# Query, gate and forget weights in a new order at the head of a decoder layer

**Profiler page.** One profiled execution on the slowest core, in us unless ns is written; L12 is line 12 of the kernel. 1 busy time (PEld: TensorE's weight loads), 2 busy tenths in 40 slices (PEclk: granted clock), 3 DMA queues, 4 the chain that ended last, 5 costly groups with the idle time before them and its releaser, 6 DMA issues.

```text
span 855.2 us, 8514 instructions; the slowest of 8 cores (851.4 to 855.2 us)
## 1 busy us (share of the span) xinstructions
PE 629.9 (74%) x3727; PEld 245.1 (29%) x3727; DVE 74.0 (9%) x146; ACT 66.8 (8%) x129; POOL 2.8 (0%) x14
## 2 busy tenths in 40 slices
PE   4999999999878865875556666656656566668886
PEld 1664777699221211610001000100000010002332
DVE  2100056113011100100000000000000000000000
ACT  3100023121021000100010000000000000000000
POOL 1000000000000000000000000000000000000000
PEclk9988787889856577876556555555555555557999
DMA  8999999998999999999999999999999999999996
GB/s 282 349 348 343 332 343 343 342 328 274 329 346 347 349 328 342 345 349 323 343 349 345 331 343 346 348 332 340 348 346 337 340 341 343 339 333 347 343 331 229
DMA packets 42109, 286.41 MB, mean 335 GB/s; under 512 B 4746, under 2 KB 6355, under 8 KB 10452
## 3 DMA queue, kind: packets, MB, share of 16 engines
q1 hardware_dynamic: 41386, 285.41, 97.9%
q10 hardware_dynamic: 688, 0.47, 0.2%
HBM read 285.34 MB, written 0.26 MB: 334 GB/s over the span
## 4 chain that ended last, share of the span: by engine, by line
DMA 81%; PE 15%; DVE 1%; SPq 1%; issue 1%; ACT 0%; DVEq 0%
DMA ring<-in_w_gu 23%; DMA ring<-in_w_down 16%; DMA ring<-in_w_gu_last 10%; DMA ring<-in_w_cq 6%; DMA ring<-in_w_ck 6%; DMA ring<-in_w_co 6%; PE bank L396 5%; DMA ring<-in_w_q 4%; DMA ring<-in_w_gz 4%; PE bank L467 3%; DMA ring<-in_w_f 3%; PE bank L383 3%; DMA ring<-in_w_out 3%; PE bank L523 2%; PE bank L374 1%; DMA ring<-in_w_cv 1%
## 5 line engine op out<-in xcount | busy, mean ns | idle before, releaser
L670 PE MATMUL bank<-ring,early 128*32 128x512 f32 (+1 forms) x768 | 163.6, 947 | 99.2 <-DMA ring<-in_w_gu 71.9
L367 PE MATMUL bank<-ring,early 128*32 128x512 f32 x600 | 117.5, 877 | 59.9 <-DMA ring<-in_w_down 34.2
L670 PEld LDWEIGHTS bank<-ring,early 128*32 128x32 f32 x768 | 19.4, 138 | 240.2 <-DMA ring<-in_w_gu 166.7
L467 PE MATMUL bank<-h_t,ring 128*128 128x256 f32 x256 | 70.3, 443 | 2.5 <-DMA ring<-in_w_f 2.5
L467 PEld LDWEIGHTS bank<-h_t,ring 128*128 128x128 f32 x256 | 56.7, 224 | 16.5 <-DMA ring<-in_w_f 4.3
L367 PEld LDWEIGHTS bank<-ring,early 128*32 128x32 f32 x600 | 14.7, 129 | 146.9 <-DMA ring<-in_w_down 70.7
L396 PE MATMUL bank<-att_t,rows 128*128 128x128 f32 x320 | 40.9, 295 | 1.1 <-DVE att_t L961 0.6
L396 PEld LDWEIGHTS bank<-att_t,rows 128*128 128x128 f32 x320 | 40.3, 210 | 1.8 <-DVE att_t L961 0.8
L374 PE MATMUL bank<-ring,early 128*32 128x512 f32 x128 | 22.7, 796 | 19.1 <-DMA ring<-in_w_ck 18.4
L677 PE MATMUL bank<-ones,consts 128*128 128x256 f32 x132 | 34.7, 399 | 0.0
L677 PEld LDWEIGHTS bank<-ones,consts 128*128 128x128 f32 x132 | 23.5, 191 | 21.6 <-issue 19.3
(11 more groups left out here) (148 smaller groups left out, 297.7 us busy)
## 6 DMA issues: line engine op xcount, KB each, us to landing
ring<-in_w_gu SPq DMA_DIRECT2D x64, 1024.0 KB, 12.2
ring<-in_w_down SPq DMA_DIRECT2D x43, 1024.0 KB, 12.0
ring<-in_w_gu_last SPq DMA_DIRECT2D x32, 768.0 KB, 11.7
ring<-in_w_q SPq DMA_DIRECT2D x16, 1024.0 KB, 12.6
ring<-in_w_cq SPq DMA_DIRECT2D x16, 1024.0 KB, 12.0
ring<-in_w_ck SPq DMA_DIRECT2D x16, 1024.0 KB, 12.1
ring<-in_w_cv SPq DMA_DIRECT2D x16, 1024.0 KB, 12.1
ring<-in_w_co SPq DMA_DIRECT2D x16, 1024.0 KB, 12.2
```

The costliest lines, as they stand in the source:

```text
L367: mm = nc.tensor.matmul(tile(to, j), operand, w[:, j * NB:(j + 1) * NB], start=first, stop=last)
L467: mm = nc.tensor.matmul(big[1 + h % 2][:, 0:SEQ], w[:, c * P:(c + 1) * P], h_t[:, c, :], start=c == 0, stop=c == DC - 1)
L670: mm = nc.tensor.matmul(tile(to[half], k, width), op_t[:, i, OWN * j:OWN * (j + 1)], w[:, k * width:(k + 1) * width], start=c == 0, stop=c ...
```

**Timings so far.**

| what | value |
|---|---|
| time, median of 2 runs | 857.79 us (855.27 to 860.31) |
| profiled execution: its own time | 856.95 us |
| span of its slowest core, number 5 | 855.2 us (all cores 851.4 to 855.2) |
| granted TensorE clock by core | 0.694 to 0.727, core 5 0.694 |
| TensorE matmul busy | 629.9 us (74%) |
| VectorE, ScalarE busy | 74.0 us, 66.8 us |
| moved by the DMA queues | 286.41 MB, mean 335 GB/s |
| rate of most slices of the span | 340 to 349 GB/s |
| chain that ended last | DMA 81%, PE 15% |
| query granules (line 367, operand h_t), 16 of them | 17.7 us busy |

**Computes.**

```python
D_MODEL = 2048; SEQ = 256; D_FF = 5632         # float32, one layer
h = rmsnorm(x, g[0])
proj = h @ w_in[l]                              # 2048 x 7168
aq, ak, av, fz, iv, qz, gz = jnp.split(proj, split_idx, axis=-1)
attn = dilated_attention(aq, ak, av, rel_bias)  # 8 heads of 128
hg = hgrn2(fz, iv, qz, gz, lb_all[l], hg_norm[l])
#   f = sigmoid(fz), decays by cumulated log f, queries silu(qz), values iv,
#   output normed, times hg_gain, times silu(gz)
mix = jnp.concatenate([attn, hg], axis=-1) @ w_out[l]
x = x + rmsnorm(mix, g[1])
# then cross-attention into 256 memory rows, and a SwiGLU FFN
```

**Patch.** The order of the 32 granules of this stage. Before, each head has its queries, one gate granule and its forget granule (4, 5, 5, 5, 5, 4, 2 and 2 granules). After, each head has four: three light ones and the forget granule. Heads 0 to 3 take three of queries, heads 4 and 5 two of queries and one of gate, heads 6 and 7 three of gate. The stream of transfers and TensorE's program follow the same tables. The positions from `G_K` on are the same as before.

```diff
-Q_BY_HEAD = (2, 3, 3, 3, 3, 2, 0, 0)
-G_Q = [sum(Q_BY_HEAD[:h]) + 2 * h + n for h in range(HEADS) for n in range(Q_BY_HEAD[h])]
-G_GATE = [2 * h + sum(Q_BY_HEAD[:h + 1]) for h in range(HEADS)]
-G_F = [g + 1 for g in G_GATE]
+Q_BY_HEAD = (3, 3, 3, 3, 2, 2, 0, 0)
+GATES_BY_HEAD = (0, 0, 0, 0, 1, 1, 3, 3)
+G_HEAD = [sum(Q_BY_HEAD[:h]) + sum(GATES_BY_HEAD[:h]) + h for h in range(HEADS)]
+G_Q = [G_HEAD[h] + n for h in range(HEADS) for n in range(Q_BY_HEAD[h])]
+G_GATE = [G_HEAD[h] + Q_BY_HEAD[h] + n for h in range(HEADS) for n in range(GATES_BY_HEAD[h])]
+G_F = [G_HEAD[h] + Q_BY_HEAD[h] + GATES_BY_HEAD[h] for h in range(HEADS)]
...
         for h, count in enumerate(Q_BY_HEAD):
             stream += [d["w_q"][c] for c in range(sum(Q_BY_HEAD[:h]), sum(Q_BY_HEAD[:h + 1]))]
-            stream += [d["w_gz"][h], d["w_f"][h]]
+            stream += [d["w_gz"][c] for c in range(sum(GATES_BY_HEAD[:h]), sum(GATES_BY_HEAD[:h + 1]))]
+            stream += [d["w_f"][h]]
...
-            def output_gate(h):
-
-                w = granule(G_GATE[h])
+            def output_gate(k):
+
+                w = granule(G_GATE[k])
                 for i in range(2):
-                    c = 2 * h + i
+                    c = 2 * k + i
...
-                output_gate(h)
+                for k in range(sum(GATES_BY_HEAD[:h]), sum(GATES_BY_HEAD[:h + 1])):
+                    output_gate(k)
                 w = granule(G_F[h])
```

**Outcome.** Run time stayed within half a per cent, down by 0.21%.

| | before | after |
|---|---|---|
| median time | 857.55 us (855.23 to 860.31, 41 executions) | 855.61 us (854.73 to 857.92, 42 executions) |
| ratio | | 0.9979, 95% interval 0.9974 to 0.9985 |
| profiled execution, spans of the cores | 851.4 to 855.2 us | 849.6 to 853.8 us |

The change is worth 1.8 us (1.3 to 2.2 us by the interval). The prediction was 855.5 us, 2.3 us less than before.

What follows compares the result with a forecast made beforehand. The prediction took the kernel to be bound by its transfers, 286 MB at about 345 GB/s. Taking back 2.3 us of a 3.6 us queue stall gave 857.8 - 2.3 = 855.5 us, between 851.5 and 859.5 us.

Steps and rivals of the forecast that it cites:

- the balance: Forget-granule stage: four granules, one of them forget, take 12.2 us of transfer and 12.2 us of matmuls; five take 15.2 and 13.3.
- the lever: Queue stall at 200 to 210 us, 3.6 us lost: TensorE 2.5 us earlier takes back about 2.3 us, carried to the end.
- the rival: Clock rises from 0.81 later in the new order: 25 us of work cost about 5 us more, 860.5 us; no chance given.
- how much earlier TensorE is: End of the last forget granule, and every step behind it up to the output projection: about 2.5 us earlier.
- after, nothing waits: Forget-granule stage, new order: granules arrive as fast as used and TensorE never catches up, so the 2.5 us wait goes.
- the sum: Whole kernel: 857.8 us less 2.3 us taken back from the queue's stall gives 855.5 us.

**Why the prediction was right, and which of its steps were not.**

**The main cause.** The time is that of the slowest of eight cores, and in the old order that is mostly a core that is granted a clock of 0.81 for a long stretch. In the profile before, cores 4 and 5 were at 0.81 from 33 to about 192 us; core 5's queue of transfers lost 3.6 us at 200 to 210 us (DMA share 0.40 and 0.88), as TensorE had not yet emptied the buffers, and its span of 855.2 us was the longest. Core 4 lost 1.4 us, the six cores at the full clock nothing, and the spans of these seven were 851.4 to 853.8 us. Over 43 executions of the kernel before, the slowest core was one with a low mean clock (under 0.695) in 27, and such cores were 2.1 to 3.0 us longer than the others; over 53 executions of the changed kernel it was one in 15, and they were no longer than the others. They were as frequent in both orders, 26% and 27% of the core spans. With half of the forget products left out, so that TensorE lagged far less, the old order ran at 0.9965 (0.9952 to 0.9977) of its time, 855.9 us, and the new order with the same cut at 855.7 us: the gain goes through TensorE's lag, and the order of transfers by itself brings nothing that these runs can tell. With 7 us of work added to the later sums in both orders, so that cores at 0.81 stand out, such cores had a mean span of 864.4 us in the old order and 861.5 us in the new one, and cores 6 and 7 lost some 3 us less of transfer at 200 to 215 us.

**Right: the balance and the lever.** The prediction said that four granules with one forget granule are 12.2 us of transfer and 12.2 us of TensorE, that the old order with five granules makes TensorE wait for 2.5 us, that the short heads at the end then leave it behind, and that an earlier TensorE pays only in the one stall of the queue. On cores at 0.81 this held. With the later sums lengthened, two such cores had waits of 2.5 and 2.7 us for forget granules in the old order and none in the new one. Three query granules and a forget granule took them 3.29 + 8.62 = 11.9 us, a little under the 12.2 us of transfer, and TensorE, which starts behind the queue, still did not catch up. Being earlier pays only in a stall: at the full clock the last forget matmul began at 124 to 127 us before and at 118 to 121 us after, and where both kernels ran on one chip the cores without a low mean clock had a mean span of 857.0 us in the old order and 857.1 us in the new one.

**Right: the rival was not the case.** The prediction's strongest rival was that the full clock comes back later in the new order. With the later sums lengthened, core 6 had 0.98 at 195 to 200 us in the old order and 0.97 in the new one.

**Mis-sized: how much earlier TensorE is.** The prediction took 2.5 us, the wait itself. Measured on two cores at 0.81 with the later sums lengthened, the last forget granule ended 5.1 and 4.2 us earlier (131.0 us on both before, 125.9 and 126.8 us after). The missing term is first the clock: on the first of these cores the old order's clock fell behind the wait from 0.81 to 0.50, the 1.2 GHz level, until 90 us, and the forget granule in it took 9.93 us in place of 8.62 us, 1.3 us more. The profile before had this too: core 5 waits at 84 to 86 us and has a clock of 0.50 at 86 to 88 us. The prediction read the wait and not the clock behind it. The section "Part 1: The HAM clock gate" of the Trainium skill, page "TensorE: Matmul & The Clock Gate", has 1.2 GHz as the state after TensorE idled; the trace agrees, 0.50 right behind the wait. The gate and query granules account for another 0.8 us (9.8 us busy in place of 9.2 us, 17.7 in place of 17.5), and on the first core the stage also began 0.8 us earlier, at 28.2 in place of 29.0 us, which is not tied to the order by any run.

Of the 5.1 us 4.2 us were left at 207 us, on the other core 3.6 of 4.2 us. They went where the clock came back to 1.00: it did so at the same moment in both orders, so the old order did more of its work at full speed. The queue got 3.5 and 2.4 us back.

**Wrong in its scope: "after, nothing waits".** This was read from one core at 0.81 and held for such cores. At the full clock TensorE waited 7.0 us for forget granules in the new order and 6.5 us in the old one (core 5 after, core 0 before). It cost nothing, since there TensorE is ahead of the queue.

**Why the sum came out anyway.** The prediction put 2.3 us on the slowest core and carried them to the time in full. Two things that it left out work against each other. The lead of TensorE is larger than 2.5 us, but no core can get back more than its own stall. And the slowest of eight moves less than the core that was mended, since some other core is then the slowest. Measured together on one chip, cores with a low mean clock were 2.4 us longer than the others in the old order and 0.2 us shorter in the new one, while the mean of the longest span fell by only 1.6 us, from 860.3 to 858.7 us. The time of the change itself gained 1.8 us. So the nearness of the forecast is in part luck, and its reasoning was complete only for the core that was read.

**More of the same lag does not bring more.** With work added both to the forget granules and to the later sums, cores at 0.81 took 879.8 us in either order. There TensorE never waited for a granule of this stage, in either order, and nothing was to be saved: the new order is worth TensorE's waits and the low clock behind them, no more.

**What to carry to other kernels.**

Read the view of all cores first, and then the granted clock by stretch on a long core and on a short one: what the slowest core shows may be true of two cores in eight. Where TensorE and the transfers are in balance and a buffer ring couples them, spread the heavy granules evenly. A wait ahead of a stage where TensorE is the limit can be paid twice, once as the wait and once at the lower clock behind it; here that was 2.5 us and 1.3 us. When a change mends only the slowest cores, count on less than what it gives them, as the next slowest core sets the time.

**What the runs showed of the hardware.**

On the cores that had it, the 0.81 clock began at 33 to 34 us in both orders. It ended at 192 to 196 us in five of the six profiles that have such cores. In the sixth, the new order with half of the forget products left out, it held until 220 us, where the clock fell to 0.50. Behind waits it dipped to 0.50 in between. It came in pairs of cores: 4 and 5 before; 2 and 3 in the new order with that cut; 0, 1, 6 and 7 in the old order with work added to forget granules and sums; 2 to 5 in the new order with it; 2, 3, 6 and 7 in the old order, and 6 and 7 in the new one, with the longer sums alone. Three more profiles have no such core. The median record of a forget matmul was 437 ns at 0.81 and 379 ns at 1.00.

The Trainium skill, page "TensorE: Matmul & The Clock Gate", section "Seeing it yourself", tells of a peak-current limiter that takes a whole die to 13/16 of the clock once a third core of the die runs dense matmuls. The level is the one in these traces, 0.81. The extent is not: cores 4 and 5 were at 0.81 while 6 and 7 of the same die were at 1.00, with all eight doing the same work. Here the measurement decides: pairs.
